# Stick-breaking with both heads in one step, and retention with centred values and added squares

**Trace summary.** The page is one execution under the profiler, slowest core; times in us unless marked ns, Lnnn a source line. Parts: engine busy times, 40 slices in busy tenths (PEclk is TensorE's granted clock), DMA queues, the critical chain, the costliest instruction groups (busy, mean ns, idle before and its releaser), DMA issues. The chain is left out here.

```text
span 4967.6 us, 56980 instructions
## 1 busy us (share of the span) xinstructions
PE 4580.3 (92%) x22856; PEld 3613.2 (73%) x22856; DVE 2375.5 (48%) x2451; ACT 1186.9 (24%) x1436; POOL 1124.8 (23%) x580
## 2 busy tenths in 40 slices
PE   7999888899999999998989999999999899998788
PEld 5888676678778787777667787877778565556667
DVE  6454665540312212899654524334242444457954
ACT  3332332111111111221211212212121222225512
POOL 2222113131313131000222322222232111112332
PEclk8999998989999999999998999999999999998888
DMA  3111213221212111122321101011110211115541
GB/s 115 53 57 53 86 68 126 68 77 41 70 41 66 43 64 55 64 85 89 136 107 70 65 14 60 28 42 41 37 51 20 83 59 60 60 49 215 193 169 60
DMA packets 115601, 365.22 MB, mean 74 GB/s; under 512 B 12916, under 2 KB 14468, under 8 KB 115272
## 3 DMA queue, kind: packets, MB, share of 16 engines
q1 hardware_dynamic: 83104, 297.15, 17.7%
q10 hardware_dynamic: 32296, 65.11, 3.5%
HBM read 267.62 MB, written 94.58 MB: 73 GB/s over the span
## 5 line engine op out<-in xcount | busy, mean ns | idle before, releaser
L390 POOL CAST b_w_hi<-b_w 128x1024 fp32r<-128x1024 f32 x246 | 280.2, 1139 | 3418.9 <-PE ps L470 2579.9
L470 PE MATMUL ps<-b_hi,b_w_hi 128*128 128x512 f32 x1920 | 779.3, 406 | 65.8 <-DVE b_w_lo L405 15.3
L470 PE MATMUL ps<-b_hi,b_w_lo 128*128 128x512 f32 x1920 | 756.6, 394 | 0.0
L470 PE MATMUL ps<-b_lo,b_w_hi 128*128 128x512 f32 x1920 | 756.6, 394 | 0.0
L392 POOL TENSOR_TENSOR b_w_lo<-b_w,b_w_hi 128x1024 fp32r<-128x1024 f32 x246 | 636.8, 2589 | 19.7
L470 PE MATMUL ps<-h_hT_hi,b_w_hi 128*128 128x512 f32 x1216 | 515.1, 424 | 12.8 <-PEq L100 5.1
L470 PEld LDWEIGHTS ps<-b_hi,b_w_hi 128*128 128x128 f32 x1920 | 365.6, 190 | 166.9 <-issue 62.1
L470 PE MATMUL ps<-h_hT_lo,b_w_hi 128*128 128x512 f32 x1216 | 485.7, 399 | 0.0
L470 PE MATMUL ps<-h_hT_hi,b_w_lo 128*128 128x512 f32 x1216 | 485.4, 399 | 0.0
L470 PEld LDWEIGHTS ps<-b_lo,b_w_hi 128*128 128x128 f32 x1920 | 366.6, 191 | 82.2 <-issue 9.3
L470 PEld LDWEIGHTS ps<-b_hi,b_w_lo 128*128 128x128 f32 x1920 | 365.9, 191 | 78.3
(11 more groups left out here) (631 smaller groups left out, 7380.1 us busy)
## 6 DMA issues: line engine op xcount, KB each, us to landing
b_w<-in_w SPq DMA_DIRECT2D x277, 512.0 KB, 3.7
scratch_x_park<-xT SPq DMA_DIRECT2D x24, 512.0 KB, 4.3
xT<-scratch_x_park SPq DMA_DIRECT2D x16, 512.0 KB, 6.4
scratch_gate_park<-ret_fill_out ACTq DMA_DIRECT2D x32, 256.0 KB, 2.0
scratch_o_park<-ret_o ACTq DMA_DIRECT2D x16, 512.0 KB, 4.0
scratch_gate_park<-rw_fill_out ACTq DMA_DIRECT2D x32, 256.0 KB, 2.0
scratch_sb_park<-rw_fill_out ACTq DMA_DIRECT2D x32, 256.0 KB, 2.0
scratch_xz_park<-sb_fill_out ACTq DMA_DIRECT2D x32, 256.0 KB, 2.0
```

Of the source, the lines that this page charges most:

```text
L390: pool.tensor_copy(hi, w).then_inc(self.rounded, 1)
L470: ins = pe.matmul(out[:, t], w, y, start=start, stop=stop)
```

**Starting point.**

| | us |
|---|---|
| time, median of 3 runs | 4963.65 (4955.13 to 4965.97) |
| the profiled execution's own time | 4969.42 |
| its span | 4967.6 |
| TensorE busy (matmul) | 4580.3 (92%) |
| VectorE busy | 2375.5 (48%) |
| ScalarE busy | 1186.9 (24%) |
| GpSimd busy | 1124.8 (23%) |

**Task.**

```python
def _retention_chunkwise(q, k, v, log_gamma):   # 4 heads, keys of 256, values of 512
    ...
# in the second block
        o = _retention_chunkwise(qh, kh, vh, log_gamma)
        mu = jnp.mean(o, axis=-1, keepdims=True)
        var = jnp.mean(jnp.square(o - mu), axis=-1, keepdims=True)
        o = ((o - mu) * lax.rsqrt(var + LN_EPS)).reshape(B, S, RET_V)
        o = (o * ret_gn_g[l].astype(jnp.float32)).astype(dt)
        o = o * jax.nn.silu(r_gate)
...
# in the third block: 8 heads of 64, SB_BLOCK = 128
def stick_breaking_attention(q, k, v):
    """q, k, v: (B, S, H, dh) -> (B, S, H*dh). A[t,s] = beta[t,s] * prod_{s<j<t} (1 - beta[t,j]), s < t."""
    b, s, h, dh = q.shape
    scale = dh ** -0.5
    outs = []
    for i in range(s // SB_BLOCK):
        q0 = i * SB_BLOCK
        end = q0 + SB_BLOCK
        qb, kb, vb = q[:, q0:end], k[:, :end], v[:, :end]
        z = jnp.einsum('bqhd,bkhd->bhqk', qb, kb).astype(jnp.float32) * scale
        t_idx = q0 + jnp.arange(SB_BLOCK)
        s_idx = jnp.arange(end)
        mask = s_idx[None, :] < t_idx[:, None]
        log_beta = jax.nn.log_sigmoid(z)
        log_keep = jnp.where(mask, jax.nn.log_sigmoid(-z), 0.0)
        after = lax.cumsum(log_keep, axis=3, reverse=True) - log_keep
        att = jnp.where(mask, jnp.exp(log_beta + after), 0.0)
        outs.append(jnp.einsum('bhqk,bkhd->bqhd', att.astype(v.dtype), vb))
    return jnp.concatenate(outs, axis=1).reshape(b, s, h * dh)
```

**Patch.** Four things change. In retention the values are centred over a head's 512 channels once they are turned (VectorE: a sum, a scaling and a subtraction), so that the outputs need no mean taken away; the product with the outputs and the subtraction on the outputs are gone, and the squares of the four channel tiles are added on VectorE, so that one tile instead of four goes into the variance product. In stick-breaking a step is a block of keys with both heads: the scores and the output products of the two heads alternate on TensorE (sums don't), the first output product of each half of the accumulator starts the accumulation itself in place of a product with zeros, the values have a buffer of their own that is loaded earlier, and the pieces of projection behind the scores and behind the sums follow two lists. VectorE now takes both heads' score passes, then both heads' kept logs. The factor 1/8 of the queries moves from a VectorE operation in each unit to the activation that stores them in an earlier stage.

```diff
@@ -1821,16 +1824,13 @@
                                 ins = pe.matmul(dst, R[:, c % 2, i * RDV + j * P:i * RDV + (j + 1) * P],
                                                 q[:, i, cs], start=False, stop=(i == 1))
                     ins.then_inc(S["out_done"], 1)
-                for src, ready, n, done, begin, end in ((o, "o_kept", NCH, "mean_done", cut[1], 40),
-                                                    (sq, "squared", 1, "var_done", 40, 4 * 16)):
-                    pe.wait_ge(S[ready], u * n + n)
-                    for half in range(2):
-                        for j in range(NV):
-                            ins = pe.matmul(A[:, half * 512:half * 512 + 512], core.mean_v[:, :],
-                                            src[:, j, half * 512:half * 512 + 512],
-                                            start=(j == 0), stop=(j == NV - 1))
-                    ins.then_inc(S[done], 1)
-                    fill.advance(pe, u, begin, end)
+                fill.advance(pe, u, cut[1], 40)
+                pe.wait_ge(S["added"], u + 1)
+                for half in range(2):
+                    t = slice(half * 512, half * 512 + 512)
+                    ins = pe.matmul(A[:, t], core.mean_v[:, :], sq[:, 0, t], start=True, stop=True)
+                ins.then_inc(S["var_done"], 1)
...
@@ -1863,10 +1863,9 @@
                     act.wait_ge(S["out_done"], u * NCH + (c + 1))
                     src = A[:, (c % 2) * 512:(c % 2) * 512 + 512].rearrange("p (n t) -> p n t", n=NV)
                     act.activation(o[:, :, c * C:c * C + C], src, ACT.Copy).then_inc(S["o_kept"], 1)
-                fill.keep_parts(act, u, 16, 32)
-                act.wait_ge(S["centred"], u + 1)
+                act.wait_ge(S["o_kept"], u * NCH + NCH)
                 act.activation(sq, o[:, :, :], ACT.Square).then_inc(S["squared"], 1)
-                fill.keep_parts(act, u, 32, 40)
+                fill.keep_parts(act, u, 16, 40)
                 act.wait_ge(S["var_done"], u + 1)
                 act.activation(att[:, :], A, ACT.Sqrt, bias=core.const(LN_EPS)).then_inc(S["rooted"], 1)
...
@@ -1893,6 +1892,12 @@
                     dve.tensor_tensor(x[:, 0, :], x[:, 0, :], turn[:, 0, :], ALU.subtract)
                     dve.tensor_tensor(x[:, 1, :], x[:, 1, :], turn[:, 1, :], ALU.add).then_inc(S["roped"], 1)
                     dve.wait_ge(S["roped"], u * 2 + (n + 1))
+                dve.wait_ge(S["v_kept"], u * NV + NV)
+                rows = v.rearrange("p c n d -> p c (n d)")
+                step(dve.tensor_reduce(v_mean[:, :], rows, axis=mybir.AxisListType.X, op=ALU.add))
+                step(dve.tensor_scalar(v_mean[:, :], v_mean[:, :], 1.0 / RDV, None, ALU.mult))
+                dve.tensor_tensor(rows, rows, v_mean[:, :].unsqueeze(2).to_broadcast([P, NCH, RDV]), ALU.subtract) \
+                    .then_inc(S["v_centred"], 1)
                 dve.wait_ge(S["prod_done"], u + 1)
                 dve.tensor_tensor(chunks(att[:, :]), chunks(A),
                                   tab[:, 0, bass.ds(u, 1), :].to_broadcast([P, NCH, C]), ALU.mult) \
...
@@ -1911,9 +1916,9 @@
                     ins.then_inc(S["r_ready"], 1)
                     dve.wait_ge(S["r_ready"], u * (NCH - 1) + (c + 1))
 
-                dve.wait_ge(S["mean_done"], u + 1)
-                dve.tensor_tensor(o[:, :, :], o[:, :, :], A.unsqueeze(1).to_broadcast([P, NV, T]), ALU.subtract) \
-                    .then_inc(S["centred"], 1)
+                dve.wait_ge(S["squared"], u + 1)
+                step(dve.tensor_tensor(sq[:, 0:2, :], sq[:, 0:2, :], sq[:, 2:4, :], ALU.add))
+                dve.tensor_tensor(sq[:, 0, :], sq[:, 0, :], sq[:, 1, :], ALU.add).then_inc(S["added"], 1)
                 dve.wait_ge(S["rooted"], u + 1)
                 step(dve.reciprocal(att[:, :], att[:, :]))
...
@@ -2319,28 +2324,32 @@
 
 
 
-    units, nt = 4, 4
-    steps = [(b, sub) for b in reversed(range(NCH)) for sub in range(2)]
-    NS = len(steps)
+    units, nt, NB = 4, 4, NCH
+    NS = 2 * NB
+    BEHIND_Z, BEHIND_SUMS, LAST = [4, 4, 5, 6, 7, 8, 9, 10], [3, 3, 4, 4, 5, 5, 5, 6], 8
...
-        diag = st.sb("diag", [P, 2, C])
-        zeros = st.sb("zeros", [P, 512])
+        diag, vT = st.sb("diag", [P, 2, C]), st.sb("vT", [P, T])
...
                     places(xz_park, 4) + places(gate_park, 2, 2 * KD), ring=1)
-        parts = 16 * fill.n // NS
-        vT = later[:, 0, :]
+        at_z = [sum(BEHIND_Z[:m]) + sum(BEHIND_SUMS[:m]) for m in range(NB)]
+        at_sums = [at_z[m] + BEHIND_Z[m] for m in range(NB)]
+        at_last = at_sums[-1] + BEHIND_SUMS[-1]
+        assert at_last + LAST == 16 * fill.n
...
+
+        def first_key(m):
+            return (NB - 1 - m) * C
...
             with sp.Fori(1, units) as u:
                 at = [sp.snap(u * (nt * P) + n * P) for n in range(nt)]
+                sp.wait_ge(S["v_turned"], u)
+                load(vT[:, :], v_loaded, at[2])
                 sp.wait_ge(S["z_done"], u * NS)
                 load(q[:, :], q_loaded, at[0])
                 load(k[:, :], k_loaded, at[1])
-                sp.wait_ge(S["att_ready"], u * NS)
-                load(vT, v_loaded, at[2])
                 yp = sp.snap(u * P - P)
                 sp.wait_ge(S["unit_free"], u + 1)
...
@@ -2377,49 +2386,58 @@
 
         @block.tensor
         def _(pe):
+            def out(u, m):
+                lo = first_key(m)
+                pe.wait_ge(S["diag_ready"], u * NS + (2 * m + 2))
+                for sub in range(2):
+                    ins = pe.matmul(O[rows(sub), lo:lo + C], v[:, NB - 1 - m, rows(sub)], diag[:, sub, :],
+                                    start=(lo + C) % 512 == 0, stop=True, skip_group_check=True)
+                    if m == 0:
+                        ins.then_inc(S["out_done"], 1)
+                pieces = spans(lo + C)
+                for n, (a, b) in enumerate(pieces):
+                    for sub in range(2):
+                        ins = pe.matmul(O[rows(sub), a:b], v[:, NB - 1 - m, rows(sub)], att[:, sub, a:b],
+                                        start=False, stop=True, skip_group_check=True)
+                        if n == len(pieces) - 1:
+                            ins.then_inc(S["out_done"], 1)
+
             with pe.Fori(0, units) as u:
-                pe.wait_ge(S["unit_free"], u + 1)
-                pe.wait_ge(v_loaded, u * 16 + 16)
-                for c in range(NCH):
-                    ins = pe.transpose(O[:, c * C:c * C + C], vT[:, c * C:c * C + C], core.ident[:, :])
-                ins.then_inc(S["v_turned"], 1)
+                pe.wait_ge(q_loaded, u * 16 + 16)
                 pe.wait_ge(k_loaded, u * 16 + 16)
-                pe.wait_ge(S["q_scaled"], u + 1)
-                for n in range(NS + 2):
-                    if n < NS:
-                        b, sub = steps[n]
-                        if n >= 2:
-                            pe.wait_ge(S["att_expd"], u * NS + (n - 1))
-                        for lo, hi in spans(b * C):
-                            ins = pe.matmul(Z[sub][:, lo:hi], k[rows(sub), b * C:b * C + C], q[rows(sub), lo:hi],
-                                            start=True, stop=True)
-                        ins.then_inc(S["z_done"], 1)
-                        fill.advance(pe, u, n * parts, (n + 1) * parts)
-                    if 1 <= n <= NS:
-                        b, sub = steps[n - 1]
-                        pe.wait_ge(S["keep_ready"], u * NS + n)
-                        for lo, hi in spans(b * C):
-                            ins = pe.matmul(Z[sub][:, lo:hi], core.triangle[:, :], keep[:, sub, lo:hi],
+                for m in range(NB):
+                    lo = first_key(m)
+                    if m:
+                        pe.wait_ge(S["att_expd"], u * NS + 2 * m)
+                    pieces = spans(lo)
+                    for n, (a, b) in enumerate(pieces):
+                        for sub in range(2):
+                            ins = pe.matmul(Z[sub][:, a:b], k[rows(sub), lo:lo + C], q[rows(sub), a:b], start=True, stop=True)
+                            if n == len(pieces) - 1:
+                                ins.then_inc(S["z_done"], 1)
+                    fill.advance(pe, u, at_z[m], at_sums[m])
+                    if m == 0:
+                        pe.wait_ge(S["unit_free"], u + 1)
+                        pe.wait_ge(v_loaded, u * 16 + 16)
+                        for c in range(NCH):
+                            ins = pe.transpose(O[:, c * C:c * C + C], vT[:, c * C:c * C + C], core.ident[:, :])
+                        ins.then_inc(S["v_turned"], 1)
+                    elif m == 1:
+                        pe.wait_ge(S["v_kept"], u + 1)
+                    if m:
+                        out(u, m - 1)
+                    for sub in range(2):
+                        pe.wait_ge(S["keep_ready"], u * NS + (2 * m + sub + 1))
+                        for a, b in pieces:
```

(147 more changed lines are left out.)

**Forecast.** The prediction took TensorE to bound both retention and stick-breaking. Its terms 49.5 + 15.4 + 42 + 3 = 110 us, taken from 4963.65 us, gave 4854 us, 8 times in 10 between 4815 and 4890 us.

**Outcome.** Faster: a run takes 2.9% less time than it did.

| | before | after |
|---|---|---|
| median | 4959.39 us (4 runs, 4948.06 to 4965.97) | 4814.93 us (4 runs, 4804.16 to 4824.0) |
| profiled execution: own time, span | 4969.42, 4967.6 us | 4813.27, 4811.5 us |
| granted TensorE clock, mean | 0.949 | 0.952 |

The ratio is 0.9705 with a 95% interval of 0.969 to 0.972: 144.5 us or 2.9% faster. The prediction was 4854 us with a range from 4815 to 4890; the time lies at the lower edge of the range, just outside, and the gain is 35 us larger than the 110 us forecast. The forecast started from 4963.65 us, the median of three runs before; a fourth run made that median 4959.39 us, and 4 of the 39 us between 4854 and 4815 us are this.

A forecast was written before the change was run, and what follows sets the result against it.

The forecast's parts named there:

- TensorE as the bound: Retention and stick-breaking: TensorE busy 920 of 930 and 525 of 540 us, so work leaving it leaves the time.
- The group norm's and the zeros' products: Retention's mean and variance products lose 49.5 us (112 of 128 records); stick-breaking's products with zeros lose 15.4 us.
- The overlap of the two heads: Stick-breaking scores and outputs: alternating the two heads makes their products overlap on TensorE, saving 42 us.
- 2n + 1 slots: Stick-breaking: time claimed for a run of 4n equal records, as two records of one head follow each other.
- 95 saved slots: Stick-breaking scores and outputs over the eight steps: about 95 slots of 0.44 us saved, 42 us.
- Few new waits: Stick-breaking's widest step: VectorE and ScalarE loops of 7 to 10 us have 14 us of TensorE work before them.
- strongest way to end slower: Stick-breaking: TensorE waits 4 us for kept logs in 32 steps, no 512-wide overlap; 5027 us; chance of slower 0.02.
- The loads of queries, keys and values: Stick-breaking: the earlier load of the values gives back about 3 us.

**Why the prediction was right in kind and wrong in size.**

**The main cause of the result.** The change made the kernel 144.5 us faster (4959.4 to 4814.9 us), and about 72 us of it, half, come from one thing: in stick-breaking the products of the two heads, which use different halves of TensorE's array, now stand next to each other and run at the same time. Counted from the start of each record to the start of the next, they took 146.5 us of TensorE's time before and 74.2 us after. With the two heads kept apart by one piece of projection (three products of the full array) and all else as changed, they took 146.4 us again, and the kernel 4896.2 us, 81.3 us more. About 13 of these are no overlap lost: the inserted pieces made the products around them dearer; 7 us of waits that went stand against them. The rest of the gain is products that are no longer made: the new retention alone gave 51.9 us (4907.9 against 4959.8 us), and leaving out the products with zeros alone gave 12.6 us. 81.3 + 51.9 + 12.6 = 145.8 us is close to the whole gain, but each of the three is uncertain by 7 us or more, so that it fits within two is luck.

**TensorE as the bound: right.** It was busy for 97 to 99% of both stages, so every microsecond taken from it was expected to come off the time. Retention lost 49.1 us of TensorE work by the rows and 49.8 us of length; the new VectorE passes there (17.7 us for the sums over the values, 17.7 us for the subtraction, 9.2 + 7.8 us for adding squares, over four units) cost nothing, since TensorE never waited for them. The centring sits where VectorE still waited 104.7 us for the score products:

```profile
L1899 DVE TENSOR_TENSOR xT<-xT,ret_v_mean 128x4096 f32<-128x4096 f32 x4 | 17.7, 4426 | 0.1
...
L1897 DVE TENSOR_REDUCE ret_v_mean<-xT 128x8 f32<-128x4096 f32 x4 | 17.7, 4420 | 194.7 <-ACT xT L1854 194.7
...
L1902 DVE TENSOR_TENSOR ret_att<-ps,ret_tab 128x1024 f32<-128x1024 f32 x4 | 4.9, 1225 | 104.7 <-PE ps L1792 104.7
```

**The group norm's and the zeros' products, 49.5 and 15.4 us: right.** Each change made alone gave 51.9 us (interval 42 to 60) and 12.6 us (10 to 23), and the forecasts lie in these intervals.

**The overlap of the two heads, 42 us: the step that failed.** That the heads would overlap was read rightly from block one, where alternating half-array products cost 64 ns and full ones 123 ns. Then the forecast took two records of one head to be a pair that the other head's first record had to stand behind, so that 4n records would take 2n + 1 slots, a slot being the time of one record, and short runs would gain little. With 2n slots the forecast's own count of 95 saved slots becomes 144, or 63 us at its 0.44 us each. The other 9 us fit what it left out: in a run of one head's scores, 512 wide, the first record is followed after 0.53 us and the last after 0.52, the others after 0.43, and two heads side by side pay this once. The sums over block one couldn't tell the two rules apart: 32 records in 17 slots or in 16 are both a bit over half. The starts of its single records could, in the trace of the kernel before: the first two of such a run are 6 ns apart. With this term at its size the sum would have been 49.5 + 15.4 + 72.3 + 3 = 140 us, against the 144.5 us that came.

The Trainium skill, in "TensorEngine Tiling (Array Packing)", section "Theoretical Speedup", gives up to 2x where one dimension is at most 64. The trace agrees, with 146.5/74.2 = 1.97 for products whose weight has 64 rows or 64 columns. In "TensorE: Matmul & The Clock Gate", section "Part 3: Packing small matmuls", it says that matmuls start and end strictly in the order of the program. The run with each head's products in a block and the two blocks next to each other (4821.6 us) differs, and the measurement decides: the first record of the second head's first product started 13 ns after the first record of the first head's first product, ahead of the first head's second product.

**Few new waits: right, and they cost a little.** TensorE's waits in the stick-breaking stage of the kernel after:

```profile
PE ps L2415 <- DMA sb_k<-scratch_sb_park: 14.9, 1, 14.9
PE ps L2432 <- DVE sb_keep L2513: 6.4, 8, 1.4
PE ps L470 <- PEq L100: 3.4, 1, 3.4
```

And of the kernel before:

```profile
PE ps L2384 <- DMA sb_later<-scratch_sb_park: 20.9, 4, 15.9
PE ps L470 <- PEq L100: 4.5, 1, 4.5
PE ps L2417 <- DVE sb_diag L2484: 3.1, 4, 0.8
PE ps L2394 <- ACT sb_att L2445: 1.5, 4, 0.4
```

The columns are the engine and line that waited, the releaser, us in all, times and the longest. The prediction's strongest way to end slower had TensorE wait 4 us for the kept logs in each of 32 steps; it waited 6.4 us for them in 8 waits. The loads of queries, keys and values cost 14.9 us instead of 20.9, 6 us gained where 3 were forecast. One wait of 1.4 us, in the third step of a unit, stands in the timeline of the kernel after like this:

```profile
4078.73 0.40 PE L470 MATMUL ps<-h_hT_hi,b_w_lo 128*128 128x512 f32 x1
4079.05 0.44 PE L2393 MATMUL ps<-sb_diag,sb_v 128*64 128x128 f32 x4
4079.32 0.39 PE L2400 MATMUL ps<-sb_att,sb_v 128*64 128x128 f32 x4
4081.09 0.91 PE L2432 MATMUL ps<-sb_keep,consts_mats 128*128 128x384 f32 x2 [1.38 <-DVE sb_keep L2513]
```

The five pieces behind the scores of that step and the output products, now faster, did not cover the way through VectorE and ScalarE to the kept logs. With the heads apart, where TensorE had more to do before the sums, this wait did not occur.

**How the stage adds up.** The stick-breaking stage is 92.4 us shorter (623.7 to 531.3 us). Counted by starts, 72.3 us are the pairs, 14.1 us the products with zeros, 5.3 us waits (30.0 to 24.7 us), and 1.3 us the rest, 93.0 us in all. By busy time the same projection pieces seem to cost more than before (329.5 us for 322.9), and so do the sums of the kept logs (79.8 for 76.6). That is only where one group's time ends and the next one's begins: projections and both kinds of sums together take 429.7 us before and 429.8 us after.

A change between products of the full array and of half of it does have a price, and single records show it. A projection record is followed by another after 0.23 us, by a score product after 0.33 us, and the first projection record behind scores is followed after 0.34 us. With the heads apart this was paid 64 times more, once for each inserted piece, and projections and sums took 12.8 us more, 0.2 us for each.

**What stays open.** What TensorE does at such a change is not shown, nor why the untouched recurrent branch took between 1120.6 and 1140.3 us.

**What to carry to other kernels.**

Where TensorE is the bound and products use half of its rows or half of its columns, put those of the other half next to them, with no full-array product between: the work of two heads then takes the time of one, even in runs of two products. Strict alternation was not needed where each head had a run of two products (four records); where it had three, the lack of it cost 0.27 us. A single piece of full-array work between the heads undid it all. Look for products that only start an accumulation or take a mean over something linear; here the start flag, and centring the inputs on an engine that would have waited, did the same without any time of TensorE. Don't price products by the busy time of their group where runs are short: the groups' tails overlap, and here they made 72 us look like 85. When you price an overlap from a long run of records, check its rule at a short run before you apply it to one.

**What the runs showed of the hardware that was not expected.**

- Two float32 products in different halves of the array ran fully side by side, record by record: 8 records of 512 columns in 1.99 us against 4 in 1.98 us, with starts 7 ns apart. Row halves (scores, 83.0 to 41.9 us) and column halves (outputs, 88.5 to 44.9 us) did so alike, by the busy time of their groups, the latter with both heads' results in the same columns of the accumulator.
- TensorE started records ahead of earlier ones that used the other half of the array: ahead of up to three that were still to start, with nothing of the full array between. With six records of the first head in front, the second head's first record started with the third, and such a run was 0.27 us longer.
- A change between full-array and half-array products cost time: 0.33 us instead of 0.23 from a projection record to the next start, and 0.34 us for the first projection record behind scores. Changes from one full-array kind to another (projection to sum) cost none, 0.23 us.
- The same untouched stage took from 1120.6 to 1140.3 us in six profiles, with a granted clock of 0.96 in the kernel before and 0.98 in the kernel after. Spans of single profiles differed by that much without the change as a cause, so compare stage lengths or medians.
